# Bank reads, step waits, routing filler products and a merged tail in a hybrid decoder layer

### Which function is being tuned?

```python
h   = rms_norm(x, mix_norm)
q_a, k_a, v_a, q_h, f_h, i_h, og_h, g_a, g_h = split(h @ w_in + b_in)
att = sliding_window_attention(q_a, k_a, v_a, sinks)          # 16 heads, window 128
qh  = silu(q_h); f = lb + (1 - lb) * sigmoid(f_h)
o_h = hgrn2_chunkwise(qh, (1 - lb) * sigmoid(-f_h), log(f), i_h)   # 8 heads of 128 x 128
hg  = rms_norm(o_h, hg_out_norm) * silu(og_h)
x  += (sigmoid(g_a) * att + sigmoid(g_h) * hg) @ w_out
x  += cross_attention(rms_norm(x, cross_norm), rms_norm(mem, mem_norm), ...)   # 4 heads
# hierarchical mixture of experts: best of 4 groups, best 2 of its 8 experts
x  += sum over the two chosen experts e: weight_e * (silu(t @ gate_e) * (t @ up_e)) @ down_e
out = rms_norm(x, final_norm)
```

### What does the change do?

- Setup: the memory's transposes go to banks 4, 5, 2, 3 in place of 0 to 3, and the first memory-key block waits for each scaled row block in turn, no longer for all eight.
- Mixer: for q = 1 and q = 4 ScalarE copies the projection (with its bias) out of the bank right behind its exponential, where VectorE read it before; VectorE multiplies the copy later. The first TensorE piece of a turn waits for VectorE's step 24 of the turn before, which is the last read of the banks, and not for the two operations behind it.
- Routing: TensorE runs nine products whose result nobody reads before it waits for the choice, and two behind the counts. One VectorE scaling of rows moves ahead of a wait.
- Finish: VectorE adds tiles 0 and 1 with two fused operations each, where there were three; TensorE adds tiles 2 and 3 in PSUM (x by the identity, each expert row by a diagonal of its weight). The squares go by halves of 512.
- Experts, overflow and finish are one block, with semaphores in place of the block ends; some tiles of the experts share memory.

```diff
+        MEM_BANKS = (4, 5, 2, 3)
...
             def memory_keys(n):
                 weights_in(n)
                 for k in range(KC):
+                    if n == 0:
+                        pe.wait_ge(mem_got, k + 1)
                     mm = pe.matmul(psum[n % 4][:, 0:MEM], ring[:, n % 4, k], mem_t[:, k], start=(k == 0),
...
-            pe.wait_ge(mem_got, KC)
             memory_keys(0)
...
+            PROJ, MIX, BANKS_READ = 12, 25, 24
...
-                        pe.wait_ge(fin, m + 1)
+                        pe.wait_ge(mst, MIX * m + BANKS_READ)
...
                                act.activation(e[c % 2][:], bank[:], ACT.Exp, bias=now[par][:, c:c + 1],
                                                scale=-1.0).then_inc(exps, 1)
+                                if q == 1:
+                                    if not (isinstance(t, int) and t == 0):
+                                        act.wait_ge(fin, t)
+                                    act.activation(qh[par][:], bank[:], ACT.Identity,
+                                                   bias=now[par][:, 5:6]).then_inc(q_ready, 1)
+                                if q == 4:
+                                    act.activation(gg[par][:], bank[:], ACT.Identity,
+                                                   bias=now[par][:, 7:8]).then_inc(og_ready, 1)
...
                         st.link(dve.reciprocal(s[:], s[:]))
-                        dve.scalar_tensor_tensor(qh[par][:], bank[:], now[par][:, 5:6], s[:], ALU.add,
-                                                 ALU.mult).then_inc(q_ready, 1)
+                        dve.wait_ge(q_ready, t + 1)
+                        st.did(dve.tensor_tensor(qh[par][:], qh[par][:], s[:], ALU.mult))
...
-                        dve.tensor_scalar(gg[par][:], bank[:], now[par][:, 7:8], None, ALU.add).then_inc(og_ready, 1)
-                        order.ended(og_ready, t + 1)
+                        order.ended(e_used, 5 * t + no + 1)
...
+            def keep_warm(n):
+                for _ in range(n):
+                    pe.matmul(psum[1][:], ident[:], x_t[:, 0], start=True, stop=True)
+            keep_warm(9)
             pe.wait_ge(chosen, 1)
...
             mm.then_inc(counts, 1)
+            keep_warm(2)
...
+            rows_scaled(KC - 1)
             dve.wait_ge(root_s, 3)
             newton(dve, st, r_s[:], a_s[:], mean_s[:], eps[:, 0:1])
             k = Steps(dve, rt)
-            rows_scaled(KC - 1)
...
-        hh = [sb(f"hh{i}", [P, FF // 2]) for i in range(2)]
-        h_t = [sb(f"hidden_t{i}", [P, 2, 2, SLOTS]) for i in range(2)]
+        hh = ee
+        h_t = [t[:].rearrange("p (c h s) -> p c h s", c=2, h=2) for t in ee]
...
+            over = overflow_pass(nc, psum, g, locals(), inner)
+            last = finish_phase(nc, psum, g, locals(), inner)
+            block = inner.enter_context(nc.Block())
...
+    ON_PE = (2, 3)
...
+    def gpsimd_last(pool):
...
+        pool.wait_ge(v["longest_set"], 1)
+        longest = pool.value_load(R["longest"][0:1, 0:1], min_val=0, max_val=SEQ - 1)
+        for q in range(2):
+            pool.wait_ge(y_stored[q], 32 * (NE // 2))
...
+    def tensor_last(pe):
+        for t in ON_PE:
+            for n, bank in enumerate(sum_banks(t)):
+                pe.matmul(bank[:], g["ident"][:], x_rows[:, t, n * 512:(n + 1) * 512], start=True, stop=False)
+        pe.wait_ge(diag_set, 1)
+        for t in ON_PE:
+            pe.wait_ge(got[t], 32)
+            for n, bank in enumerate(sum_banks(t)):
+                for u, y in enumerate((y1, y2)):
+                    mm = pe.matmul(bank[:], diag[:, ON_PE.index(t), u], y[:, t, n * 512:(n + 1) * 512], start=False,
+                                   stop=(u == 1))
+                mm.then_inc(pe_summed, 1)
...
+        def total(t):
+            dve.wait_ge(got[t], 32)
+            k.link(dve.scalar_tensor_tensor(y1[:, t], y1[:, t], R["weight_1"][:, t:t + 1], x_rows[:, t], ALU.mult,
+                                            ALU.add))
+            dve.scalar_tensor_tensor(x_rows[:, t], y2[:, t], R["weight_2"][:, t:t + 1], y1[:, t], ALU.mult,
+                                     ALU.add).then_inc(summed, 1)
...
+        total(0)
+        total(1)
+        for t in range(NT):
+            scaled(t)
```

More of the change, by code:

```diff
@@ L779, in _ @@
                 dve.sem_inc(fin, 1)
+                dve.sem_inc(mst, MIX)
                 order = Order(dve)
@@ L794, in turn @@
                         dve.wait_ge(cur, t + 1)
-                    mst_ = Steps(dve, mst, m, MIX) if m is not None else None
+                    mst_ = Steps(dve, mst, m + 1, MIX) if m is not None else None
                     for q in range(NB):
@@ L856, in proj @@
                         st.link(dve.reciprocal(s[:], s[:]))
+                        dve.wait_ge(og_ready, t + 1)
                         dve.tensor_tensor(gg[par][:], gg[par][:], s[:], ALU.mult).then_inc(proj_done, 1)
@@ L1417, in expert_phase @@
         longest_f = sb("longest_f", [P, 1])
-        place, slot_no = (sb(n, [P, NT, NE]) for n in ("place", "slot_no"))
+        place, slot_no = (yy[1][:, n * NT * NE:(n + 1) * NT * NE].rearrange("p (t e) -> p t e", e=NE) for n in range(2))
         in_pass = sb("in_pass", [P, NT, SEQ // SLOTS - 1])
@@ L1454, in take_hidden @@
         def take_hidden(act, q, bank):
-            return act.activation(h_t[q][:].rearrange("p c h s -> p (c h s)"), bank[:, 0:2 * P], ACT.Copy)
+            return act.activation(h_t[q].rearrange("p c h s -> p (c h s)"), bank[:, 0:2 * P], ACT.Copy)
         def down(pe, q, w, bank):
@@ L1480, in expert_phase @@
             stored = s2("y_stored")
-            block = inner.enter_context(nc.Block())
+            longest_set = sem("longest_set")
             G, R_, U, Y, T = psum[0], psum[1], (psum[2], psum[3]), (psum[4], psum[5]), (psum[6], psum[7])
@@ L1502, in over_experts, with sync_main @@
                     turn(e, e % 2, e % WB, e // 2, e // WB)
-            @block.sync
-            def _(sp):
+            def sync_main(sp):
                 def turn(e, q, w, i, j):
@@ L1515, in _, with tensor_main @@
                 over_experts(sp, turn)
-            @block.tensor
-            def _(pe):
+            def tensor_main(pe):
                 def gather_of(e, q):
@@ L1571, in _, with scalar_main @@
                 pe.transpose(T[0][0:1, 0:P], longest_f[:], ident[:]).then_inc(maxrow_got, 1)
-            @block.scalar
-            def _(act):
+            def scalar_main(act):
                 act.preload_act_table_set(LN_EXP_SET)
@@ L1643, in row_table, with gpsimd_main, vector_main @@
                 dve.tensor_reduce(longest_f[:], R["at_slot"][:], AX.XY, ALU.max).then_inc(maxrow, 1)
-            @block.gpsimd
-            def _(pool):
+            def gpsimd_main(pool):
                 pool.iota(e_base[:], [[SLOTS, NE]], base=0, channel_multiplier=0,
                           allow_small_or_imprecise_dtypes=True).then_inc(e_base_set, 1)
-            @block.vector
-            def _(dve):
+            def vector_main(dve):
                 def choose(e, q):
@@ L1677, in _, with overflow_pass @@
                 k.link(dve.tensor_reduce(at1[0:1, 0:1], T[0][0:1, 0:P], AX.X, ALU.max))
[L1678 to L1684, removed]
+                dve.tensor_copy(R["longest"][:], at1[0:1, 0:1]).then_inc(longest_set, 1)
+            over = overflow_pass(nc, psum, g, locals(), inner)
+            last = finish_phase(nc, psum, g, locals(), inner)
+            block = inner.enter_context(nc.Block())
+            @block.sync
+            def _(sp):
+                sync_main(sp)
+                over["sync"](sp)
+                last["sync"](sp)
+            @block.tensor
+            def _(pe):
+                tensor_main(pe)
+                over["tensor"](pe)
+                last["tensor"](pe)
+            @block.scalar
+            def _(act):
+                scalar_main(act)
+                over["scalar"](act)
+                last["scalar"](act)
+            @block.gpsimd
+            def _(pool):
+                gpsimd_main(pool)
+                last["gpsimd"](pool)
+            @block.vector
+            def _(dve):
+                vector_main(dve)
+                over["vector"](dve)
+                last["vector"](dve)
+def overflow_pass(nc, psum, g, v, ctx):
     R = g["routing"]
@@ L1694, in overflow_pass @@
     PASSES = SEQ // SLOTS - 1
[L1695 to L1767, removed]
-                    [P, NT, NE]), ALU.subtract))
-                pick(dve, e, 0, at_pass).then_inc(picked, 1)
-                gate, up = (U[:, c * 256:c * 256 + 256] for c in (0, 1))
-                dve.wait_ge(ex, n + NE + 1)
-                st.link(dve.tensor_scalar(ee[:], ee[:], BIG, 1.0, ALU.min, ALU.add))
-                st.link(dve.reciprocal(ee[:], ee[:]))
-                st.link(dve.tensor_tensor(hh[:], gate, ee[:], ALU.mult))
-                st.close()
```

(229 more changed lines are left out.)

14 lines of the change are left out of this document (7 added, 7 removed).

### Where does the old version spend its time?

One profiled execution on the slowest core, in us unless ns is written; L12 is line 12 of the kernel. 1 busy time (PEld: TensorE's weight loads), 2 busy tenths in 40 slices (PEclk: granted clock), 3 DMA queues, 4 the chain that ended last, 5 costly groups with the idle time before them and its releaser, 6 DMA issues. The chain is left out here.

```text
span 1398.4 us, 16001 instructions
## 1 busy us (share of the span) xinstructions
PE 1311.5 (94%) x5930; PEld 675.0 (48%) x5930; DVE 615.3 (44%) x1085; ACT 302.7 (22%) x685; POOL 107.7 (8%) x171
## 2 busy tenths in 40 slices
PE   6999999999999999989999996999999999999980
PEld 5764656566665655686445553333333333333320
DVE  3343777878787869662122213311211211211215
ACT  3010313132332313131111123111111111111112
POOL 2000111111111112020100000000000000000002
PEclk9999999999999999999999998999999999999995
DMA  6712212122212123202226433499999999999975
GB/s 202 231 55 77 70 50 61 46 60 60 59 46 60 45 60 106 75 16 95 76 75 240 195 120 121 158 406 420 420 420 420 421 421 421 421 421 421 419 278 195
DMA packets 164733, 278.37 MB, mean 199 GB/s; under 512 B 5864, under 2 KB 108493, under 8 KB 164429
## 3 DMA queue, kind: packets, MB, share of 16 engines
q1 hardware_dynamic: 156352, 261.63, 49.6%
q10 hardware_dynamic: 7181, 11.90, 2.4%
q0 software_dynamic: 1152, 4.19, 0.8%
HBM read 265.12 MB, written 12.58 MB: 199 GB/s over the span
## 5 line engine op out<-in xcount | busy, mean ns | idle before, releaser
L582 PE MATMUL bank<-h_mix,weights_0lo 128*128 128x512 f32 x384 | 169.5, 595 | 8.4 <-DVE qh L842 6.4
L1666 DVE TENSOR_SCALAR ee<-ee 128x256 f32<-128x256 f32 x32 | 9.4, 294 | 366.6 <-ACT ee L1609 366.6
L582 PE MATMUL bank<-h_mix,weights_0hi 128*128 128x512 f32 x384 | 169.5, 595 | 0.0
L1431 PE MATMUL bank<-kv_rows,select 128*64 128x512 f32 x512 | 119.8, 611 | 1.9 <-DVE select L1424 1.9
L582 PEld LDWEIGHTS bank<-h_mix,weights_0lo 128*128 128x128 f32 x384 | 71.6, 190 | 94.5 <-issue 86.7
L582 PEld LDWEIGHTS bank<-h_mix,weights_0hi 128*128 128x128 f32 x384 | 71.4, 190 | 81.8 <-issue 81.8
L713 ACT ACTIVATE kv_rows<-bank,now 128x512 f32<-128x512 f32 x40 | 27.3, 683 | 228.3 <-PE bank L582 184.4
L1431 PEld LDWEIGHTS bank<-kv_rows,select 128*64 128x64 f32 x512 | 34.6, 139 | 64.2 <-issue 62.0
L580 PEld LDWEIGHTS bank<-weights_0lo,h_mix 128*128 128x128 f32 x512 | 58.4, 192 | 3.8 <-issue 3.8
L1069 PE MATMUL bank<-x_rows,ring 128*128 128x512 f32 x128 | 56.6, 605 | 3.1 <-PEq L426 3.1
L1069 PE MATMUL bank<-weights_2down,ring 128*128 128x512 f32 x128 | 57.1, 597 | 1.7 <-DVE weights_2down L1262 1.7
(11 more groups left out here) (301 smaller groups left out, 1878.2 us busy)
## 6 DMA issues: line engine op xcount, KB each, us to landing
weights_0lo<-in_w_gate_up SPq DMA_DIRECT2D x11, 2048.0 KB, 17.3
weights_0hi<-in_w_gate_up SPq DMA_DIRECT2D x11, 2048.0 KB, 22.1
weights_0down<-in_w_down SPq DMA_DIRECT2D x11, 2048.0 KB, 21.0
weights_1down<-in_w_down SPq DMA_DIRECT2D x11, 2048.0 KB, 21.8
weights_1lo<-in_w_gate_up SPq DMA_DIRECT2D x11, 2048.0 KB, 18.2
weights_1hi<-in_w_gate_up SPq DMA_DIRECT2D x11, 2048.0 KB, 22.6
weights_2lo<-in_w_gate_up SPq DMA_DIRECT2D x10, 2048.0 KB, 17.7
ring<-in_w_gate_up SPq DMA_DIRECT2D x10, 2048.0 KB, 22.2
```

What stands on the lines that cost most here:

```text
L582: mm = pe.matmul(bank[:], ring[q][:, k], h_mix[:, k], **ends)
L1431: mm = pe.matmul(bank[half * SLOTS:(half + 1) * SLOTS, :], sel[q][:, t], h_rows[:, t, half * 512:(half + 1) * 512], start=(t == 0), stop=( ...
L1666: st.link(dve.tensor_scalar(ee[q][:], ee[q][:], BIG, 1.0, ALU.min, ALU.add))
```

### What were the times without the change?

| what | value |
|---|---|
| median of 3 runs | 1401.03 us (1399.75 to 1401.58) |
| the profiled execution: its own time, its span | 1400.2 us, 1398.4 us |
| TensorE busy | 1311.5 us, 94% of the span |
| VectorE, ScalarE, GpSimd busy | 615.3, 302.7, 107.7 us |
| 0 to 35 us (setup): TensorE busy, granted clock, DMA share | 22.64 us, 0.90, 0.61 |
| 70 to 665 us (mixer): the same | 575.15 us, 0.99, 0.21 |
| 850 to 900 us (routing, first experts): the same | 37.28 us, 0.83, 0.35 |
| 900 to 1335 us (experts): the same | 435.00 us, 1.00, 1.02 |
| 1335 to 1400 us (last experts, finish): the same | 23.06 us, 0.73, 0.57 |

### Faster or slower?

Run time went down by 0.84%.

The changed kernel takes 1389.67 us (median of 5 runs, 1384.83 to 1391.84) against 1400.75 us (1398.72 to 1401.58): a ratio of 0.9916 with a 95% interval of 0.9897 to 0.9936. It is faster by 11 us, not by the 25 us forecast, and lies above the range. The profiled execution took 1391.13 us, its span 1389.4 us.

The account below looks back on a forecast made before the run. TensorE (94% busy) was taken to bound the kernel up to the last expert, a serial chain the finish; setup 3, mixer 11, routing 4.5 and finish 6.5 us sum to 25 us, hence 1376 us, range 1368 to 1387 us.

Parts of the forecast that it names:

- The mixer, 11 us forecast: Mixer: TensorE's 6.4 us query-bank wait and most of 8.4 us for the previous turn's mix go: 11 us net.
- a little given back: Mixer: ScalarE's two extra copies a turn and VectorE's order cost a little of the gain, leaving 11 us.
- ScalarE's extra copies: Mixer danger: they delay decays and score exponentials, TensorE waits 2 to 3 us in eight turns: about 1406 us; slower 0.03.
- The setup, 3 us forecast: Setup: TensorE's 3.8 us wait for the scaled memory becomes a chase of VectorE block by block: 3 us.
- The routing, 4.5 us forecast: Routing: first gather at full clock behind nine products, 2.9 us; shorter counts and earlier row scaling, about 1.5 us.
- The finish, 6.5 us forecast: Finish: first gather about 2 us earlier without two block ends; halved VectorE sums give 4.5 us more.
- what was won ahead of the experts: Experts: their weight stream starts when first gate and up products free a buffer, so earlier gains move the whole stage.

### Why was the prediction wrong: the gain of the mixer was counted from idle time?

The direction was right and the size was not: 1376 us (1368 to 1387) forecast, 1389.67 us measured, 11 us won of 25. Of the 9.0 us between the two profiled executions the setup has 1.8 us, the mixer 2.7, the routing 2.0 and the finish 2.4.

**The mixer, 11 us forecast, about 3 us measured: the step that failed.** The forecast added up two waits of TensorE, 6.4 us until VectorE had read the bank of the query projection and most of 8.4 us until VectorE had finished the mix of the turn before, and took them as won once ScalarE read that bank and the second wait ended two operations earlier. Both waits did go as described; only one of 2.5 us was left, in the last turn. But beside TensorE's way through a turn runs VectorE's, 36.2 us with hardly a wait, from the exponential of the last projection over the mix and the queries to the scaled attention probabilities, which TensorE needs after its fourth projection. Before the change VectorE had them 0.17 us ahead of TensorE, so no wait showed there. After it TensorE came to them too early, and waited 1.76 us a turn there, where it had waited 0.75 and 1.01 us at the two other places. The turn went from 66.43 to 66.3 us. This is shown by three runs. With the mixer's part alone the kernel took 1397.5 us against 1401.0 us, with the new wait of 9.6 us. With VectorE's scaling of the probabilities moved ahead in its order, and nothing else, the kernel before stayed at 1400.2 us. With that move in the changed kernel it took 1382.3 us, 7.3 us less, at 65.3 us a turn. So the main cause of the missing gain is VectorE's chain, which bounded the turn next to TensorE; the forecast had VectorE's order in only as a little given back, with ScalarE's copies about 1 us of 12. It is not ScalarE's extra copies, which the forecast named as the danger: no wait of TensorE for a score exponential or a decay appeared.

The Trainium skill ("Perfetto Trace Analysis", section "Optimization Strategy") says to look for the gaps on the engine one optimises for, find the semaphore behind each and make that dependency come sooner. The trace agrees that the gaps found that way close, 1.76 us a turn; it adds that the turn shortened by 0.1 us, because another dependency was due at the same moment.

**The setup, 3 us forecast, 1.83 us measured.** The forecast turned TensorE's wait of 3.8 us for the scaled memory into a chase of VectorE row block by row block. The wait fell to 1.1 us, and TensorE began its first memory keys 2.86 us earlier (13.33 against 16.19 us). The two key blocks then took 9.98 us in place of 8.96 us. That is not the chase: VectorE had scaled all eight row blocks by 15.93 us, 0.40 us each. TensorE started into a stretch at the lower clock level: the granted clock was 0.56 from 13.3 to 19.9 us, with a median product of 634 ns, and 1.00 from 20 to 23 us, with 379 ns. Before, TensorE stood idle through the first part of such a stretch (0.50 from 13.9 to 16.1 us) and worked only in the rest of it (0.57 from 16.2 to 20.4 us, then 1.00). In two other executions of the same new setup the two blocks took 8.69 and 10.17 us, and the gain was 2.8 and 0.8 us.

**The routing, 4.5 us forecast, 2.0 us measured.** The forecast took 2.9 us from the gather of the first expert's rows, which TensorE would run at full clock behind products whose result nobody reads (fillers), and 1.5 us from shorter counts and an earlier row scaling. The moved row scaling brought the choice 0.3 us nearer to the last logits, and the gather fell from 6.56 to 3.65 us as forecast. What was missed is that the two fillers behind the counts hold the end of the block, which the gather waits for: it started 1.2 us later behind the counts than before. The clock fell around the counts all the same, and it was these two that ran slowly (granted clock 0.68 from 866.5 to 870.4 us, 1.00 in the gather). Without these two the gather started 1.75 us sooner and ran 1.8 us longer, which gives the same time. Without any filler the way from the counts to the first expert took 14.5 us against 14.0 us, so the 2.9 us for the gather were mis-sized: in this pair the fillers are worth half a microsecond. Four executions without fillers took 14.1 to 15.7 us, and the forecast had read the longest of them.

Without any filler TensorE ran slower after 9.8 us of idle time: the granted clock was 0.50 from 863 to 868 us, the first counts took 0.64 us against 0.41 us with fillers and the gather 5.39 us against 3.65 us. The Trainium skill ("TensorE: Matmul & The Clock Gate", section "What's actually happening") says that the slow clock is the default and that activity releases it; the trace agrees, since the granted clock was 1.00 again from 873.4 to 880 us and the next gather took 3.65 us.

**The finish, 6.5 us forecast, 2.4 us measured.** Without the two block ends the first gather of expert rows by indirect DMA started 4.76 us after the last expert's products, before 7.40 us: 2.6 us won where 2 us were forecast. In the profiled execution 1.7 us of it went to those last products, 5.35 us long in place of 3.65 us; no run ties that to the change, as both lengths occur on either side: with the scaling of the probabilities moved and nothing else the kernel before took 5.35 us for them, the changed kernel with that move 3.65 us. The step that failed is the one behind it, 4.5 us from halved sums on VectorE and from TensorE's share: 1.5 us came. TensorE's products for the last two tiles started only when the rows of tile 2 had landed and took 9.32 us, at a granted clock of 0.58 from 1373 to 1378.5 us, and the chain ran over them; that TensorE would come back from idling the forecast had said. With all four tiles' sums on VectorE in the fused form the kernel took 1389.0 us, the same, and VectorE then waited 1.23 us for the gathered rows of tile 1: with shorter sums the gathers bind.

**What was right:** what was won ahead of the experts moved the whole expert stage: 6.56 us at its first product, 6.56 us at its last product group, with the DMA share at 1.03.

### What carries over to other kernels?

A bottleneck engine's idle time is a price list only if nothing else is due at the place where the engine arrives next: look up, for each operand that it takes without waiting, how long it had been ready, and count no more than the smallest of these margins. Here the smallest margin was 0.17 us and the turn got 0.13 us shorter. Where the margin is small, shorten both ways in one edit; here the edits to either alone measured 3.5 and 0.8 us, the second not clear of noise. Work that holds a block's end has a price even if it fills an idle engine: the two fillers behind the counts cost as much as they gave (13.97 us with them, 14.01 us without).

### What did the runs show of the hardware that was not expected?

TensorE's products slow down for some microseconds inside dense work, without a long wait ahead of them, at places that differ between executions. In the changed kernel one projection of the mixer, and a later one of the same form:

```profile
229.75 9.26 PE L586 MATMUL bank<-h_mix,weights_0hi 128*128 128x512 f32 x16
...
241.90 7.08 PE L586 MATMUL bank<-h_mix,weights_0hi 128*128 128x512 f32 x16
```

The granted clock was 0.50 from 228 to 233 us, the lower of the two levels (1.2 and 2.4 GHz), though TensorE's longest wait in that turn ahead of it was 1.75 us, and the turn that holds it took 69.64 us (199.98 to 269.62 us) against 66.3 us: 3.3 us. The changed kernel with all sums on VectorE had such a turn at the same place (69.65 us), the one without any filler at the sixth interval between turns (69.64 us), and the one without the two late fillers nowhere; its single run was 1385.14 us. The kernel before had its slow stretches around the last turn and in the first blocks of the cross phase. So two profiles can differ by 3 us in a stage that no edit touched, and runs of the changed kernel spread over 7 us (granted clock over the whole run 0.985 in the slowest, 0.990 in the fastest); a stage's gain of this size has to be read from unslowed turns, 66.43 us before and 66.3 us after. What sets these stretches off was not tried.
